# A fused attention and expert block: the last modulation chunk's sums moved between the up products of tile 0

## The chip, the cores and the metric

The kernel runs on one core of a Trainium2 chip. The time is that of the device for one launch, in microseconds (us). Engines: TensorE (PE) does matmuls and transposes, VectorE (DVE) and ScalarE (ACT) elementwise work, GpSimd (POOL) issues the gathers, SyncE (SP) issues the other DMAs. "PEld" is TensorE's loading of weights.

## The reference

One decoder block over 256 tokens of width 1024, float32:

```python
mod = (silu_c @ w_ada[l] + b_ada[l])[:, None, :]
shift1, scale1, gate1, shift2, scale2, gate2 = jnp.split(mod, 6, axis=-1)
h = rms_norm(x, norm1_g[l]) * (1.0 + scale1) + shift1
z = h @ w_in[l]              # q, k, v of two groups of 8 heads, and two merge gates
...
mixed = jax.nn.sigmoid(g_a) * (y_a @ w_up_fox[l]) + jax.nn.sigmoid(g_b) * (y_b @ w_up_moba[l])
x = x + gate1 * (mixed @ w_out[l])
h2 = rms_norm(x, norm2_g[l]) * (1.0 + scale2) + shift2
x = x + gate2 * peer_ffn(h2, w_peer_q[l], peer_sub_keys[l], peer_u[l], peer_v[l])
```

`peer_ffn` scores each token's 8 queries against sub-keys, chooses 16 experts for each head, gathers a row of `peer_u` and one of `peer_v` for each, and adds the `peer_v` rows with weights from a gelu of the `peer_u` dots. These gathers are 256 x 8 x 16 rows of 8 KB, 268 MB.

## The kernel before

Tokens lie on partitions, in two tiles of 128. Each engine runs its own program in the order in which it is written, and semaphores tie them together. Weights come in chunks of 2 MB into a ring of four places (`ring`, `NW`); the list `chunks` gives the order, and SP (`chunk(n)`, line 488 on) issues a chunk when the one that held its place has been read (`await_chunk_read`). Its last six are modulation chunks 10 and 11, up 0, up 1, out 0 and out 1 (with one gate chunk ahead of chunk 10). Out 0 takes the place of modulation chunk 10, out 1 that of chunk 11, up 0 that of chunk 9, and up 1 that of the last gate chunk, which is free when VectorE has made its last low part (`w_lo`, line 654).

The modulation row `mod` is made in 12 chunks of 512 columns (`("ada", n)`). For each, VectorE adds up 8 weight blocks times `silu` over partitions' own rows (`partials`, lines 636 and 639: 8 sums of 128x512), TensorE adds over the partitions with a matrix of ones (`ada_row`, line 1390: a row product), and ScalarE copies the result (`row_out`, line 1154) to `rows`. The sums of chunk n stand in half n % 2 of `wide`, which is also where the mixed rows of the up products go. Chunk 11 is the second half of gate 2, which is read only at a tile's end (`finish`).

The attention runs in 19 steps (`attention`, `ALL_STEPS`). Step u holds the logits of item u, the turning of the probabilities of item u - 2 (line 1535), the value product of item u - 3, and `between(u)`: some blocks of the gate product (`GATE_STEP`; lines 1436 to 1438), `ADA_STEP[u]` sums on VectorE, and, where `ADA_LATE` has the step, a row product. VectorE makes the score's maximum for a step ahead of its sums, and ScalarE the exponentials and scaled probabilities behind that.

Behind the attention come, for tile 0: the row product of chunk 11, four up products (`up(0, c, g)`, line 1561, four matmuls each, which are 8 half matmuls in the profile; VectorE multiplies each by its gate, lines 851 and 854), the turns of the mixed rows (`turn_wide`, line 1384; ScalarE copies each, line 1248), the output product in four parts of 256 columns (line 1576; parts 0 and 1 read out 0, parts 2 and 3 out 1; first over the first half of the rows, then over the second), the second norm, the queries (line 1595), the choice of the first 8 experts (`choose_first`), whose ids (line 925) let POOL issue the first gathers (line 590). Tile 1's up and output products lie among these. SP, behind the chunks, issues the second norm's gain row, the sub-keys, x, and the query weights (`peer_run`) of groups 0, 1, 2 and 3, two heads each.

PSUM has six banks, taken in the order of `psum_plan`: an item waits until the bank's holder of six items ago has been read.

```python
ADA_LATE = {3: 6, 6: 7, 10: 8, 14: 9, 16: 10}
ADA_STEP = (3, 3, 3, 3, 2, 2, 2, 2, 2, 2, 2, 2, 3, 3, 3, 3, 3, 3, 2)
```

Of the kernel before, what the change touches and what calls it, by code (L numbers as in the profile page):

```python
# [39 lines left out]
ADA = 12  # L40
ADA_FIRST = 4
# [12 lines left out]
ITEMS = [(t, g, p) for t in range(2) for g in range(2) for p in range(HEAD_PAIRS)]  # L54
ALL_STEPS = len(ITEMS) + LAG + 1

ADA_LATE = {3: 6, 6: 7, 10: 8, 14: 9, 16: 10}
ADA_LAST = 11
ADA_LATE_FIRST = min(ADA_LATE.values())
ADA_STEP = (3, 3, 3, 3, 2, 2, 2, 2, 2, 2, 2, 2, 3, 3, 3, 3, 3, 3, 2)  # L60

GATE_STEP = (2, 2, 2, 2, 2, 3, 3, 2, 2, 1, 1, 2, 1, 1, 1, 2, 2, 1, 0)

# [77 lines left out]
def psum_plan(tiles):  # L141

    items = [("xT", t, h) for t in range(tiles) for h in range(2)]
    items += z_order(tiles)
    for u in range(ALL_STEPS):
        for what, i in (("S", u), ("PT", u - LAG), ("y", u - LAG - 1)):
            if 0 <= i < len(ITEMS):
                items.append((what,) + ITEMS[i])
        if u in ADA_LATE:
            items.append(("ada", ADA_LATE[u]))  # L150
    items.append(("ada", ADA_LAST))
    items += [("up", 0, c, g) for c in range(2) for g in range(2)]
    items += [("mixT", 0, h) for h in range(2)]
    items += [("o", 0, q) for q in range(4)]
    items.append(("up", 1, 0, 0))
    items += [("h2T", 0, h) for h in range(2)]
    items += query_items(0, 0)
    items += [("up", 1, 1, 0), ("up", 1, 0, 1), ("up", 1, 1, 1)]
    items += [("mixT", 1, h) for h in range(2)]
    items += [("o", 1, q) for q in range(2)]  # L160
    later = [(SLOT["h2T1"], 0, [("h2T", 1, h) for h in range(2)])]
    for t in range(tiles):
        later += [(slot, 1, query_items(t, m)) for m, slot in enumerate(SLOT["queries"][t]) if slot is not None]
    for _, _, keys in sorted(later, key=lambda entry: entry[:2]):
        items += keys
    return {key: n for n, key in enumerate(items)}
# [7 lines left out]
def block_kernel(nc, x, small, b_ada, b_fgate, norm2_g, ada_t, in_t, up_t, out_t, peer_t, keys_t, peer_uv, out):  # L174
# [6 lines left out]
    slopes = [2.0 ** (-8.0 * (h + 1) / HEADS) for h in range(HEADS)]  # L181
    plan = psum_plan(TILES)
    assert sum(GATE_STEP) == NGATE * KD and len(GATE_STEP) == ALL_STEPS
    assert sum(ADA_STEP) == (ADA - ADA_LATE_FIRST) * KD and len(ADA_STEP) == ALL_STEPS
    assert TILES == 2 and KD == 8 and GW == 512 and NG * TOPK == ROWS

    chunks = [("ada", n) for n in range(ADA_FIRST)]
# [8 lines left out]
    with ExitStack() as ctx:  # L196
        def sb(name, shape, dt=F32):
            return ctx.enter_context(nc.sbuf_tensor(name, shape, dt))
# [51 lines left out]
        pf = flat[:, 640:640 + 4 * TOPK]  # L250

        sums = wide.rearrange("p (a n) -> p a n", a=2)
        yT = sb("yT", [P, TILES, 2, 4, P])
        dist_i = yT[:, 0, 0, :, :].rearrange("p b n -> p (b n)")[:, 0:T].bitcast(I32)
        qp = sb("qp", [P, 2, 2, P])
# [170 lines left out]
        def await_item(eng, key):  # L426

            if key in turned_no:
                eng.wait_ge(s_turned, turned_no[key] + 1)
            else:  # L430
                eng.wait_ge(s_item, plan[key] + 1)
# [56 lines left out]
        @block.sync  # L488
        def _(sp):
            def chunk(n):  # L490
                what, m = chunks[n]
                if n >= NW:
                    await_chunk_read(sp, n - NW)
                dst = ring[:, n % NW, :, :]
                src = {"ada": ada_t, "z": in_t, "up": up_t, "out": out_t}[what][m]
                sp.dma_start(dst, src).then_inc(s_chunk[n % NW], 16)

            def peer_run(m, r):
                first, last = peer_from[m][r:r + 2]
                sp.dma_start(peer_runs[m][r], peer_t[m, :, first:last, :]).then_inc(s_peer[m], 16)  # L500

            sp.dma_start(sm[:], small).then_inc(s_small, 16)
            sp.dma_start(x_sb[:], x[0].rearrange("(t p) d -> p t d", p=P)).then_inc(s_x, 16)
            for n in range(ADA_FIRST - 1):
                chunk(n)
            n, part = ADA_FIRST - 1, KD // 2
            sp.dma_start(ring[:, n, 0:part, :], ada_t[n, :, 0:part, :]).then_inc(s_ada_half, 16)
            sp.dma_start(ring[:, n, part:KD, :], ada_t[n, :, part:KD, :]).then_inc(s_chunk[n], 16)
            sp.wait_ge(s_zero, 2)
            for r, at in zip(MOD_ROW, (2, 3, 4, 5)):  # L510
                sp.dma_start(rows[0:1, r, :], b_ada[0:1, at * D:(at + 1) * D]).then_inc(s_bias, 16)
            for n in range(ADA_FIRST, len(chunks)):
                chunk(n)
            await_block(sp, NZ * KD - 1)
            sp.dma_start(g2_row, norm2_g[0].partition_broadcast(P)).then_inc(s_g2, 16)
            sp.dma_start(skT[:], keys_t).then_inc(s_keys, 16)
            await_item(sp, ("S", 1, 1, HEAD_PAIRS - 1))
            sp.dma_start(x_sb[:], x[0].rearrange("(t p) d -> p t d", p=P)).then_inc(s_x, 16)
            peer_run(0, 0)
            await_item(sp, ("y", 1, 1, HEAD_PAIRS - 1))  # L520
            for r in range(2):
                peer_run(1, r)
            await_item(sp, ("up", 0, 1, 1))
            for r in range(1, 4):
                peer_run(2, r)
            sp.wait_ge(s_norm2_row, 1)
            peer_run(2, 0)
            peer_run(3, 0)
            await_item(sp, ("up", 1, 1, 1))
            peer_run(3, 1)  # L530
            await_item(sp, ("qp", 1, 1))
            peer_run(3, 2)
            for t in range(TILES):
                for h in range(2):
                    cut = slice(h * HALF, (h + 1) * HALF)
                    sp.wait_ge(s_yrow, 2 * t + h + 1)
                    sp.dma_start(out[0, t * P:(t + 1) * P, cut], x_sb[:, t, cut]).then_inc(s_stored, 16)
            sp.wait_ge(s_stored, 32 * TILES)
# [61 lines left out]
        def _(dve):  # L600
# [22 lines left out]
            def partials(first, last):  # L623

                for j in range(first, last):
                    n, k = j // KD, j % KD
                    acc = sums[:, n % 2, :]
                    no = chunk_no["ada", n]
                    w = ring[:, no % NW, k, :]
                    if k == 0:  # L630
                        dve.wait_ge(s_chunk[no % NW], 16 * (no // NW + 1))
                        if n >= ADA_FIRST + 2:
                            await_item(dve, ("ada", n - 2))
                        r, h = (n - ADA_FIRST) // 2, n % 2
                        bias = rows[:, MOD_ROW[r], h * HALF:(h + 1) * HALF]
                        link(dve.scalar_tensor_tensor(out=acc, in0=w, scalar=silu[:, 0:1], in1=bias,
                                                      op0=ALU.mult, op1=ALU.add))
                        continue
                    ins = dve.scalar_tensor_tensor(out=acc, in0=w, scalar=silu[:, k:k + 1], in1=acc,  # L639
                                                   op0=ALU.mult, op1=ALU.add)  # L640
                    if k < KD - 1:
                        link(ins)
                    else:
                        ins.then_inc(s_acc, 1)
# [388 lines left out]
                dve.wait_ge(s_yrow, 2 * t + 2)  # L1033

            attention()
            await_item(dve, ("ada", ADA - 1))
            for c_ in range(2):
                for g in range(2):
                    up(0, c_, g)
            norm2_scale()  # L1040
            for n in range(4):
                out_part(0, n)
# [22 lines left out]
        def _(act):  # L1065
# [83 lines left out]
            def row_out(n):  # L1149

                key = ("ada", n)
                await_item(act, key)
                r, h = MOD_ROW[(n - ADA_FIRST) // 2], n % 2
                read(act.activation(rows[:, r, h * HALF:(h + 1) * HALF], bank(key)[:], ACT.Copy), key)
# [47 lines left out]
            def sigmoids(t):  # L1202
                act.wait_ge(s_gz, 4 * TILES)
                for c_ in range(2):
                    for g in range(2):
                        z = gates[:, t, 2 * g + c_, :]
                        act.activation(z, z, ACT.Sigmoid).then_inc(s_sigmoid, 1)
# [131 lines left out]
                    stage()  # L1339

            attention()
            row_out(ADA_LAST)
            sigmoids(0)
            sigmoids(1)
            for h in range(2):
                to_tT(0, "mixT", h)
            warm_root()
# [15 lines left out]
        def _(pe):  # L1363
# [23 lines left out]
            def ada_row(n):  # L1387

                pe.wait_ge(s_acc, n + 1)
                done(pe.matmul(fill(("ada", n))[:], ones[:], sums[:, n % 2, :], start=True, stop=True))  # L1390

            def ada_first(n):

# [234 lines left out]
                    ins.then_inc(s_added, 1)  # L1628

            attention()  # L1630
            ada_row(ADA_LAST)
            for n in range(4):
                up(0, n // 2, n % 2)
            turn_wide(0, 0)
            for n in range(2):
                out_part(0, n, (0,))
# [72 lines left out]
```

## Time and profile before

| what | value |
|---|---|
| median of 3 runs | 903.43 us (902.26 to 903.75) |
| the profiled execution | span 901.5 us, first to last instruction |
| busy: PE, DVE, ACT, POOL | 774.0, 613.4, 346.4, 286.3 us |
| DMA | 336.70 MB, mean 373 GB/s |
| mean granted clock of TensorE | 0.980 |

The span is the profiled execution's own time from its first to its last instruction; the runs' times also hold what lies around it. The times of the runs agree within 1.5 us. A slice of the page is a fortieth of the span, 22.5 us.

### The profile page before, as it was taken

Reading aid. Unit: us, or ns where it says so; the run is one execution under the profiler, and the core shown is the slowest. Engines: PE = TensorE matmul, PEld = TensorE weight load, DVE = VectorE, ACT = ScalarE, POOL = GpSimd, SP = SyncE. Lnnn points to the kernel's source line nnn. Section 1 sums busy time; section 2 is a strip of 40 time slices with the busy share of each in tenths; the row PEclk is TensorE's granted clock in tenths of the full one; section 3 lists DMA queues with packets and bytes.
Section 4 is the critical chain, followed back from the end, with each engine's and each line's share of the span. In section 5 each row is a group of like instructions: output and inputs, shape, how many; then the busy total and the mean of one; then the engine's idle time right before and its main releaser. Section 6 shows DMA issues by size and latency. Waiting matters only on the chain.

```text
span 901.5 us, 8445 instructions
## 1 busy us (share of the span) xinstructions
PE 774.0 (86%) x2526; PEld 417.5 (46%) x2526; DVE 613.4 (68%) x1420; ACT 346.4 (38%) x1027; POOL 286.3 (32%) x279
## 2 busy tenths in 40 slices
PE   4999999999999999999997778787777777777777
PEld 2477877667556566565652333233322233222232
DVE  6788798963587977848669788758744444444445
ACT  3458688872243342423423242322422222222222
POOL 4000000000244445453537344453343333333320
PEclk9999999999999999999999989999999999999999
DMA  9978454679399999999999999999999999999994
GB/s 374 422 268 293 165 206 190 251 308 406 109 376 423 418 421 422 416 422 422 420 421 422 421 422 419 422 422 421 423 420 423 420 422 421 421 422 421 422 421 202
DMA packets 44100, 336.70 MB, mean 373 GB/s; under 512 B 4884, under 2 KB 5012, under 8 KB 7320
## 3 DMA queue, kind: packets, MB, share of 16 engines
q0 software_dynamic: 37152, 268.45, 71.8%
q1 hardware_dynamic: 6888, 67.72, 19.1%
q8 instruction: 20, 0.33, 0.1%
q14 instruction: 24, 0.20, 0.1%
q10 hardware_dynamic: 16, 0.00, 0.0%
HBM read 335.11 MB, written 1.05 MB: 373 GB/s over the span
## 4 chain that ended last, share of the span: by engine, by line
PE 49%; DMA 36%; DVE 10%; ACT 3%; issue 2%; SPq 0%; DVEq 0%; ACTq 0%
DMA ring<-in_peer_uv,eid 28%; PE ps_y L1625 21%; PE bank L1595 6%; DMA rows<-in_peer_uv,eid 4%; DMA extra<-in_peer_uv,eid 4%; PE bank L1561 3%; DVE ring L1019 2%; PE bank L1436 2%; PE bank L1438 2%; PE bank L1437 2%; PE bank L1576 2%; PE ps_y L1436 1%; PE ps_y L1438 1%; PE ps_y L1437 1%; PE ps_y L1400 1%
## 5 line engine op out<-in xcount | busy, mean ns | idle before, releaser
L1625 PE MATMUL ps_y<-ring,diag 128*128 128x512 f32 x572 | 275.5, 621 | 57.5 <-ACT diag L1311 57.5
L590 POOL DMA_INDIRECT ring<-in_peer_uv,eid x142 | 156.4, 1102 | 419.8 <-DVE eid L925 228.3
L1019 DVE CUSTOM_DVE_ANT_0 ring<-ring,gates 128x1024 f32<-128x1024 f32 x143 | 173.3, 1225 | 100.4 <-DMA ring<-in_peer_uv,eid 99.7
L1625 PEld LDWEIGHTS ps_y<-ring,diag 128*128 128x128 f32 x572 | 109.4, 197 | 205.5 <-issue 118.8
L1299 ACT ACTIVATE mask<-mask 128x2 f32<-128x2 f32 (+1 forms) x132 | 26.7, 202 | 364.1 <-DVE mask L1019 364.0
L1311 ACT ACTIVATE diag<-ident,mask 128x128 f32<-128x128 f32 x256 | 87.3, 386 | 0.3
L1625 PE MATMUL ps_y<-rows,diag 128*128 128x512 f32 x136 | 63.6, 611 | 9.6 <-ACT diag L1311 9.6
L1304 ACT ACTIVATE mask<-g_sb,mask 128x1 f32<-128x1 f32 x256 | 61.9, 287 | 4.3
L1019 DVE CUSTOM_DVE_ANT_0 rows<-rows,gates 128x1024 f32<-128x1024 f32 x34 | 41.2, 1224 | 31.1 <-DMA rows<-in_peer_uv,eid 31.0
L654 DVE TENSOR_TENSOR w_lo<-ring,w_hi 128x512 fp32r<-128x512 f32 x76 | 50.7, 685 | 11.5 <-PE bank L1438 10.0
L1115 ACT ACTIVATE w_hi<-ring 128x512 fp32r<-128x512 f32 x76 | 45.5, 626 | 24.4 <-PE bank L1438 23.9
L1625 PE MATMUL ps_y<-kz,diag 128*128 128x512 f32 x88 | 40.2, 599 | 7.6 <-ACT diag L1311 7.6
L1625 PEld LDWEIGHTS ps_y<-rows,diag 128*128 128x128 f32 x136 | 25.8, 194 | 45.2 <-issue 26.9
L590 POOL DMA_INDIRECT rows<-in_peer_uv,eid x34 | 34.9, 1027 | 33.0 <-PE ps_y L1625 29.1
L639 DVE SCALAR_TENSOR_TENSOR rows<-ring,silu,rows 128x512 f32<-128x512 f32 x56 | 41.9, 749 | 1.1
L1625 PE MATMUL ps_y<-gates,diag 128*128 128x512 f32 x72 | 34.7, 604 | 8.3 <-ACT diag L1311 8.3
L1019 DVE CUSTOM_DVE_ANT_0 kz<-kz,gates 128x1024 f32<-128x1024 f32 x22 | 26.7, 1223 | 18.6 <-DMA kz<-in_peer_uv,eid 18.6
L1436 PE MATMUL bank<-w_hi,hT_hi 128*128 128x512 f32 x88 | 36.1, 410 | 0.0
L1438 PE MATMUL bank<-w_lo,hT_hi 128*128 128x512 f32 x88 | 34.3, 390 | 0.0
L1437 PE MATMUL bank<-w_hi,hT_lo 128*128 128x512 f32 x88 | 34.3, 390 | 0.0
L590 POOL DMA_INDIRECT kz<-in_peer_uv,eid x22 | 22.8, 1036 | 35.2 <-PE ps_y L1625 21.4
L1625 PE MATMUL ps_y<-spare,diag 128*128 128x512 f32 x52 | 25.2, 606 | 8.9 <-ACT diag L1311 7.6
(230 smaller groups left out, 1192.7 us busy)
## 6 DMA issues: line engine op xcount, KB each, us to landing
ring<-in_ada_t SPq DMA_DIRECT2D x11, 2048.0 KB, 9.7
ring<-in_in_t SPq DMA_DIRECT2D x10, 2048.0 KB, 10.3
ring<-in_up_t SPq DMA_DIRECT2D x2, 2048.0 KB, 8.7
ring<-in_out_t SPq DMA_DIRECT2D x2, 2048.0 KB, 13.7
ring<-in_peer_uv,eid POOLq DMA_INDIRECT x142, 28.9
x_sb<-in_x SPq DMA_DIRECT2D x2, 1024.0 KB, 12.1
ring<-in_ada_t SPq DMA_DIRECT2D x2, 1024.0 KB, 21.4
kz<-in_peer_t SPq DMA_DIRECT2D x1, 2048.0 KB, 23.4
```

What stands on the lines that cost most here:

```text
L590: pool.indirect_dma_start(uv_row(n), None, peer_uv, bass.IndirectOffsetOnAxis(ap=eid[:, n:n + 1], axis=0)).then_inc(s_uv[name], 16)
L639: ins = dve.scalar_tensor_tensor(out=acc, in0=w, scalar=silu[:, k:k + 1], in1=acc, op0=ALU.mult, op1=ALU.add)
L654: dve.tensor_tensor(w_lo[:, j % NLO, :], w, w_hi[:, j % NHI, :].bitcast(F32), ALU.subtract).then_inc(s_w_lo, 1)
L1019: dve.tensor_tensor_reduce(u_row(n), u_row(n), h2[:, n // P, :], 1.0, 0.0, ALU.mult, ALU.add, adot[:, at:at + 1]).then_inc(s_dot, 1)
L1115: act.activation(w_hi[:, j % NHI, :], ring[:, no % NW, k, :], ACT.Copy).then_inc(s_w_hi, 1)
L1304: act.activation(ew[:, c_:c_ + 1], g_sb[:, n:n + 1], ACT.Copy, scale=gel[:, c_:c_ + 1]).then_inc(s_ew, 1)
L1311: act.activation(diag[:, n % ND, :], ident[:], ACT.Copy, scale=ew[:, c_:c_ + 1]).then_inc(s_diag, 1)
L1436: pe.matmul(spot, hT_hi[:, k, at], hi, start=(k == 0), stop=False)
L1437: pe.matmul(spot, hT_lo[:, k, at], hi, start=False, stop=False)
L1438: ins = pe.matmul(spot, hT_hi[:, k, at], lo, start=False, stop=(k == KD - 1))
L1595: ins = pe.matmul(b[:, j * P:(j + 1) * P], peer_block(m // 2, k)[:, at:at + P], tT[:, t, k, :], start=(k == 0), stop=(k == KD - 1))
L1625: ins = pe.matmul(ps_y[:, cut], diag[:, n % ND, :], v_row(n)[:, cut], start=first, stop=last)
```

## The change

Chunk 11's eight sums leave steps 16 to 18 of the attention: VectorE now makes 3, 2 and 3 of them ahead of its first, second and third up step (`ADA_UP`), in `tmp[:, 1, :]` in place of a half of `wide` (`ada_sums`). TensorE makes the row product of chunk 11 behind the four up products, and ScalarE copies it behind the sigmoids. The other 40 sums are dealt out anew over the steps, and the row products of chunks 7 to 10 come at steps 7, 11, 15 and 18. VectorE's wait behind the attention is for chunk 10's row product. SP issues out 1 (whose place chunk 11 holds) behind the gain row, the sub-keys, x and the first query weights. In the PSUM plan chunk 11 stands behind the up products.

```diff
--- before.py
+++ after.py
@@ -54,10 +54,11 @@
 ITEMS = [(t, g, p) for t in range(2) for g in range(2) for p in range(HEAD_PAIRS)]
 ALL_STEPS = len(ITEMS) + LAG + 1
 
-ADA_LATE = {3: 6, 6: 7, 10: 8, 14: 9, 16: 10}
+ADA_LATE = {3: 6, 7: 7, 11: 8, 15: 9, 18: 10}
 ADA_LAST = 11
 ADA_LATE_FIRST = min(ADA_LATE.values())
-ADA_STEP = (3, 3, 3, 3, 2, 2, 2, 2, 2, 2, 2, 2, 3, 3, 3, 3, 3, 3, 2)
+ADA_STEP = (3, 3, 2, 2, 2, 2, 2, 2, 2, 2, 2, 2, 2, 2, 2, 2, 3, 3, 0)
+ADA_UP = (3, 2, 3)
 
 GATE_STEP = (2, 2, 2, 2, 2, 3, 3, 2, 2, 1, 1, 2, 1, 1, 1, 2, 2, 1, 0)
 
@@ -148,8 +149,8 @@
                 items.append((what,) + ITEMS[i])
         if u in ADA_LATE:
             items.append(("ada", ADA_LATE[u]))
+    items += [("up", 0, c, g) for c in range(2) for g in range(2)]
     items.append(("ada", ADA_LAST))
-    items += [("up", 0, c, g) for c in range(2) for g in range(2)]
     items += [("mixT", 0, h) for h in range(2)]
     items += [("o", 0, q) for q in range(4)]
     items.append(("up", 1, 0, 0))
@@ -181,7 +182,7 @@
     slopes = [2.0 ** (-8.0 * (h + 1) / HEADS) for h in range(HEADS)]
     plan = psum_plan(TILES)
     assert sum(GATE_STEP) == NGATE * KD and len(GATE_STEP) == ALL_STEPS
-    assert sum(ADA_STEP) == (ADA - ADA_LATE_FIRST) * KD and len(ADA_STEP) == ALL_STEPS
+    assert sum(ADA_STEP) + sum(ADA_UP) == (ADA - ADA_LATE_FIRST) * KD and len(ADA_STEP) == ALL_STEPS
     assert TILES == 2 and KD == 8 and GW == 512 and NG * TOPK == ROWS
 
     chunks = [("ada", n) for n in range(ADA_FIRST)]
@@ -250,6 +251,11 @@
         pf = flat[:, 640:640 + 4 * TOPK]
 
         sums = wide.rearrange("p (a n) -> p a n", a=2)
+
+        def ada_sums(n):
+
+            return tmp[:, 1, :] if n == ADA_LAST else sums[:, n % 2, :]
+
         yT = sb("yT", [P, TILES, 2, 4, P])
         dist_i = yT[:, 0, 0, :, :].rearrange("p b n -> p (b n)")[:, 0:T].bitcast(I32)
         qp = sb("qp", [P, 2, 2, P])
@@ -509,7 +515,7 @@
             sp.wait_ge(s_zero, 2)
             for r, at in zip(MOD_ROW, (2, 3, 4, 5)):
                 sp.dma_start(rows[0:1, r, :], b_ada[0:1, at * D:(at + 1) * D]).then_inc(s_bias, 16)
-            for n in range(ADA_FIRST, len(chunks)):
+            for n in range(ADA_FIRST, len(chunks) - 1):
                 chunk(n)
             await_block(sp, NZ * KD - 1)
             sp.dma_start(g2_row, norm2_g[0].partition_broadcast(P)).then_inc(s_g2, 16)
@@ -517,6 +523,7 @@
             await_item(sp, ("S", 1, 1, HEAD_PAIRS - 1))
             sp.dma_start(x_sb[:], x[0].rearrange("(t p) d -> p t d", p=P)).then_inc(s_x, 16)
             peer_run(0, 0)
+            chunk(len(chunks) - 1)
             await_item(sp, ("y", 1, 1, HEAD_PAIRS - 1))
             for r in range(2):
                 peer_run(1, r)
@@ -624,7 +631,7 @@
 
                 for j in range(first, last):
                     n, k = j // KD, j % KD
-                    acc = sums[:, n % 2, :]
+                    acc = ada_sums(n)
                     no = chunk_no["ada", n]
                     w = ring[:, no % NW, k, :]
                     if k == 0:
@@ -1033,10 +1040,13 @@
                 dve.wait_ge(s_yrow, 2 * t + 2)
 
             attention()
-            await_item(dve, ("ada", ADA - 1))
-            for c_ in range(2):
-                for g in range(2):
-                    up(0, c_, g)
+            await_item(dve, ("ada", ADA_LAST - 1))
+            done = ADA * KD - sum(ADA_UP)
+            for n in range(4):
+                if n < len(ADA_UP):
+                    partials(done, done + ADA_UP[n])
+                    done += ADA_UP[n]
+                up(0, n // 2, n % 2)
             norm2_scale()
             for n in range(4):
                 out_part(0, n)
@@ -1339,9 +1349,9 @@
                     stage()
 
             attention()
-            row_out(ADA_LAST)
             sigmoids(0)
             sigmoids(1)
+            row_out(ADA_LAST)
             for h in range(2):
                 to_tT(0, "mixT", h)
             warm_root()
@@ -1387,7 +1397,7 @@
             def ada_row(n):
 
                 pe.wait_ge(s_acc, n + 1)
-                done(pe.matmul(fill(("ada", n))[:], ones[:], sums[:, n % 2, :], start=True, stop=True))
+                done(pe.matmul(fill(("ada", n))[:], ones[:], ada_sums(n), start=True, stop=True))
 
             def ada_first(n):
 
@@ -1628,9 +1638,9 @@
                     ins.then_inc(s_added, 1)
 
             attention()
-            ada_row(ADA_LAST)
             for n in range(4):
                 up(0, n // 2, n % 2)
+            ada_row(ADA_LAST)
             turn_wide(0, 0)
             for n in range(2):
                 out_part(0, n, (0,))
```

VectorE, at the attention's end (from the last `w_lo` but one) and through tile 0's up steps. Before:

```order
L654 TENSOR_TENSOR w_lo<-ring,w_hi 128x512
L639 SCALAR_TENSOR_TENSOR rows<-ring,silu,rows 128x512 x3
L830 RECIPROCAL rsum<-rsum 128x2
L654 TENSOR_TENSOR w_lo<-ring,w_hi 128x512
L636 SCALAR_TENSOR_TENSOR rows<-ring,silu,rows 128x512
L639 SCALAR_TENSOR_TENSOR rows<-ring,silu,rows 128x512 x7
L851 TENSOR_TENSOR rows<-gates,bank 128x512
L851 TENSOR_TENSOR tmp<-gates,bank 128x512
L854 TENSOR_TENSOR rows<-rows,tmp 128x512
L851 TENSOR_TENSOR rows<-gates,bank 128x512
L851 TENSOR_TENSOR tmp<-gates,bank 128x512
L854 TENSOR_TENSOR rows<-rows,tmp 128x512
```

and with the change (lines 643 and 646 are the sums, 858 and 861 the up steps):

```order
L661 TENSOR_TENSOR w_lo<-ring,w_hi 128x512
L646 SCALAR_TENSOR_TENSOR rows<-ring,silu,rows 128x512 x6
L643 SCALAR_TENSOR_TENSOR tmp<-ring,silu,rows 128x512
L646 SCALAR_TENSOR_TENSOR tmp<-ring,silu,tmp 128x512 x2
L858 TENSOR_TENSOR rows<-gates,bank 128x512
L646 SCALAR_TENSOR_TENSOR tmp<-ring,silu,tmp 128x512 x2
L858 TENSOR_TENSOR tmp<-gates,bank 128x512
L861 TENSOR_TENSOR rows<-rows,tmp 128x512
L646 SCALAR_TENSOR_TENSOR tmp<-ring,silu,tmp 128x512 x3
L858 TENSOR_TENSOR rows<-gates,bank 128x512
L858 TENSOR_TENSOR tmp<-gates,bank 128x512
L861 TENSOR_TENSOR rows<-rows,tmp 128x512
```

The 8 sums behind the last low part are 6, the other two being earlier; chunk 11's, in `tmp`, stand between the up steps.

TensorE, from the last value product of the attention to the second turn of the mixed rows. Before:

```order
L1543 MATMUL bank<-spare,v_sb 128x256 x2
L1390 MATMUL bank<-rows,ones 128x512
L1561 MATMUL bank<-ring,yT 128x512 x16
L1384 MATMUL bank<-ident,rows 128x128 x4
L1576 MATMUL bank<-ring,tT 128x256 x8
L1384 MATMUL bank<-ident,rows 128x128 x4
```

and with the change (lines 1553, 1400, 1571, 1394 and 1586 are the former 1543, 1390, 1561, 1384 and 1576):

```order
L1553 MATMUL bank<-spare,v_sb 128x256 x2
L1400 MATMUL bank<-rows,ones 128x512
L1571 MATMUL bank<-ring,yT 128x512 x16
L1400 MATMUL bank<-tmp,ones 128x512
L1394 MATMUL bank<-ident,rows 128x128 x4
L1586 MATMUL bank<-ring,tT 128x256 x8
L1394 MATMUL bank<-ident,rows 128x128 x4
```

The product ahead of the ups is now that of chunk 10, and that of chunk 11 (from `tmp`) stands ahead of the first turn.

SP, its queue of DMAs from the up weights on. Before:

```order
L496 DMA ring<-in_up_t 128x4096 x2
L496 DMA ring<-in_out_t 128x4096 x2
L515 DMA extra<-in_norm_g 128x1024
L516 DMA skT<-in_keys_t 128x2048
L518 DMA x_sb<-in_x 128x2x1024
L500 DMA kz<-in_peer_t 128x4096
L500 DMA v_sb<-in_peer_t 128x2048
L500 DMA spare<-in_peer_t 128x2048
```

and with the change:

```order
L502 DMA ring<-in_up_t 128x4096 x2
L502 DMA ring<-in_out_t 128x4096
L521 DMA extra<-in_norm_g 128x1024
L522 DMA skT<-in_keys_t 128x2048
L524 DMA x_sb<-in_x 128x2x1024
L506 DMA kz<-in_peer_t 128x4096
L502 DMA ring<-in_out_t 128x4096
L506 DMA v_sb<-in_peer_t 128x2048
L506 DMA spare<-in_peer_t 128x2048
```

The second output weights stand behind four other transfers and ahead of group 1's query weights (`v_sb`, `spare`).

## Rows read from the trace of the kernel before

**Rows 1.** The page: busy us and share of each engine, DMA rate by slice

```profile
PE 774.0 (86%) x2526; PEld 417.5 (46%) x2526; DVE 613.4 (68%) x1420; ACT 346.4 (38%) x1027; POOL 286.3 (32%) x279
...
GB/s 374 422 268 293 165 206 190 251 308 406 109 376 423 418 421 422 416 422 422 420 421 422 421 422 419 422 422 421 423 420 423 420 422 421 421 422 421 422 421 202
```

**Rows 2.** Page and POOL's timeline: DMA queue of the gathers, first gather

```profile
q0 software_dynamic: 37152, 268.45, 71.8%
```

```profile
239.46 1.11 POOL L590 DMA_INDIRECT ring<-in_peer_uv,eid  x1 [228.28 <-DVE eid L925]
```

**Rows 3.** Windows: us; busy of PE, PEld, DVE, ACT, POOL; clock; DMA share; GB/s

```profile
193.20:208.00 14.80, 14.80 (x37) 6.62 (x36) 2.75 (x4) 6.69 (x12) 0.00 (x0) 1.00 1.00 408
...
208.00:229.00 21.00, 20.22 (x90) 15.41 (x88) 10.91 (x25) 5.49 (x14) 0.00 (x0) 1.00 0.84 346
...
229.00:246.00 17.00, 15.14 (x68) 9.38 (x68) 7.58 (x28) 2.06 (x6) 3.80 (x4) 1.00 0.28 98
```

**Rows 4.** TensorE's waits in the attention, and its rows at three of them

```profile
PE bank L1535 <- ACT score L1226: 2.2, 3, 1.2
```

```profile
157.73 0.63 PE L1535 MATMUL bank<-ident,score 128*128 128x128 f32 x4 [0.64 <-ACT score L1226]
...
158.65 1.02 PE L1390 MATMUL bank<-rows,ones 128*128 128x512 f32 x2
...
161.99 0.60 PE L1535 MATMUL bank<-ident,score 128*128 128x128 f32 x4
...
175.95 0.63 PE L1535 MATMUL bank<-ident,score 128*128 128x128 f32 x4 [1.17 <-ACT score L1226]
```

**Rows 5.** VectorE's timeline: start us, us, line, tiles, idle before

```profile
170.05 2.32 DVE L639 SCALAR_TENSOR_TENSOR rows<-ring,silu,rows 128x512 f32<-128x512 f32 x3
...
185.46 0.67 DVE L654 TENSOR_TENSOR w_lo<-ring,w_hi 128x512 fp32r<-128x512 f32 x1
...
186.82 5.47 DVE L639 SCALAR_TENSOR_TENSOR rows<-ring,silu,rows 128x512 f32<-128x512 f32 x7
...
197.75 0.69 DVE L851 TENSOR_TENSOR rows<-gates,bank 128x512 f32<-128x512 f32 x1 [5.45 <-PE bank L1561]
```

**Rows 6.** Chain from 190 us, then TensorE's timeline behind the up products

```profile
194.22 13.73 PE bank L1561 x32
...
213.30 10.36 PE bank L1576 x48
```

```profile
193.20 1.02 PE L1390 MATMUL bank<-rows,ones 128*128 128x512 f32 x2
...
194.06 13.90 PE L1561 MATMUL bank<-ring,yT 128*128 128x512 f32 x32
...
209.17 3.69 PE L1576 MATMUL bank<-ring,tT 128*128 128x256 f32 x16 [0.78 <-ACT tT L1248]
```

**Rows 7.** ScalarE's timeline: probabilities of step 9, copy of the turned rows

```profile
160.91 0.90 ACT L1226 ACTIVATE score<-score,rsum 128x256 f32<-128x256 f32 x2
...
208.43 0.60 ACT L1248 ACTIVATE tT<-bank 128x512 f32<-128x512 f32 x1 [8.00 <-PE bank L1384]
```

**Rows 8.** SP's timeline, then DMA issues of 175, 186.1, 192.3, 194.1 (us to landing)

```profile
186.15 0.33 SPq L496 DMA_DIRECT2D ring<-in_up_t  x1
...
192.33 0.33 SPq L496 DMA_DIRECT2D ring<-in_out_t  x1
...
194.15 0.49 SPq L500 DMA_DIRECT2D kz<-in_peer_t  x1
```

```profile
ring<-in_up_t SPq DMA_DIRECT2D x1, 2048.0 KB, 7.7
```

```profile
ring<-in_up_t SPq DMA_DIRECT2D x1, 2048.0 KB, 9.7
```

```profile
ring<-in_out_t SPq DMA_DIRECT2D x1, 2048.0 KB, 13.3
```

```profile
kz<-in_peer_t SPq DMA_DIRECT2D x1, 2048.0 KB, 23.4
```

## The prediction

> **What bounds the kernel now.** I read the page first: the busy shares and the 40 slices [rows 1]. TensorE is busy 86% of the span, but from the gathers on (from the thirteenth slice on, 270 us) the DMA engines move some 421 GB/s in every slice but the last, and no slice has over 423. Those 27 slices of 22.5 us hold 256 MB of the 268 MB that the gathers bring [rows 2]: whatever comes later at their start comes later at the end. The first gather is issued at 239.46 us [rows 2], and until 270 the next ones wait for places in the ring that tile 1's products of TensorE read. Nothing in the diff touches this part, so **the end moves by what the first gathers and those products move**, one for one. Both hang on TensorE, the first gather by the experts of tile 0: the windows [rows 3] show it busy 14.80 of the 14.80 us from 193.2, then 20.22 of 21.00 and 15.14 of 17.00. So I look at what TensorE does, or waits for, between step 0 of the attention (113 us) and 239 us.
>
> Inside the attention its waits are few. The list has three for the scaled probabilities, 2.2 us together, the longest 1.2 [rows 4]. The last sum of chunk 11 ends at 192.29 us (186.82 + 5.47), and TensorE begins the row product at 193.20 without a wait [rows 5, 6]. So the sums of chunk 11 are not what TensorE waits for today; VectorE idles 5.45 us behind them.
>
> **The row product.** It takes 0.86 us of TensorE (193.20 to 194.06) [rows 6]. The change takes it from ahead of tile 0's four up products and puts it behind them, ahead of the turn of the mixed rows. TensorE is busy all the way, so it is -0.86 at the front and +0.86 at the back: 0. On ScalarE its copy (128x512, 0.60 us like the one at 208.43 [rows 7]) now comes just ahead of the copy of the turned rows. The turn lies in the 0.48 us from the ups' end (194.22 + 13.73 = 207.95) to 208.43, so the copy is held up by 0.60 - 0.48 = 0.12 us, with the hand-over some 0.15, and TensorE waits for it already (0.78 us before its first output product [rows 6]): **+0.15**.
>
> **The eight sums between the up products.** 8 x 0.75 = 6.0 us of VectorE. An up product takes 13.73 / 4 = 3.43 us of TensorE, VectorE's share of it is 0.69 or 1.38 us [rows 5, 6], and the ups start 0.86 earlier, at 193.2. Three sums end at 195.5, ahead of the first product (196.6); its multiply ends at 197.4, two sums at 198.9, ahead of the second product (200.1), which is through at 201.5; three sums end at 203.8, a little after the third product (203.5), and the fourth is at 206.9. VectorE is then level again, and the row product at 206.9 finds its sums made. Cost 0; the cover is what VectorE waits for these products today, 5.45 us ahead of the first alone.
>
> **The sums in the attention.** Steps 2, 3, 12, 13, 14 and 15 have 2 instead of 3, step 18 none, and row products 7, 8, 9 and 10 come at steps 7, 11, 15 and 18 instead of 6, 10, 14 and 16. Two things meet.
> - At 175.95 TensorE waits 1.17 us for probabilities of step 12, behind VectorE's three sums at 170.05 (2.32 us) [rows 4, 5]. One sum less: -0.76.
> - The row product at 158.65 sits in the shadow of VectorE today: the next transpose starts at 161.99, and the probabilities for it were ready at 160.91 + 0.90 = 161.81 [rows 4, 7], from a VectorE that had no gap. With this product moved to step 11, TensorE comes 0.86 earlier, waits about 0.85, and has the product after it. +0.85, which also makes step 12 late.
> I take these as cancelling (+0.1), and another 0.1 back at step 4, where one sum of step 2 is gone: **0**. Bounds: all 2.2 us of waits vanish, or the 0.86 stays: -2.2 to +0.9.
>
> **The second output weights (out 1).** This is the part that I expect to decide. Today they are issued at 192.33 and land 13.3 us later, at 205.6 [rows 8]. TensorE first wants them at 213.30, in the third output part (the chain's 48 half products behind the second turn [rows 6]). Slack 7.7 us. Now they wait for chunk 11's last sum, 203.8, so issue 203.9, and on the SP queue they stand behind the norm row, the keys, x and the first query weights (2 MB). Today out 1 goes ahead of those four.
>
> What they queue behind is what counts. A 2 MB load alone lands in 7.7 us, one with others behind it in 9.7, and the first query weights, issued at 194.15 at the end of a filled queue, took 23.4, until 217.55 [rows 8]. Between the issue of up 1 (186.15) and 217.55 seven transfers passed back to back: up 1, out 0, out 1, norm row, keys, x, query weights, in 31.4 us. The changed order holds the same seven, out 1 last, and the queue stays full: out 0 is issued at about 189.0, when the last sum of chunk 10 is done, before up 1 has landed, and the four behind it by 193; out 1 joins at 203.9, while the query weights still run (to about 208). So out 1 lands 31.4 us after up 1's issue. Up 1 waits for the last w_lo of the gates, at 185.46 today [rows 5]. Four sums fewer are ahead of it (-3.0), against 0.85 of lateness from step 12 and some 0.35 of waiting for logits: 184.3. Landing 184.3 + 31.4 = **215.7**.
> TensorE wants it at 213.30 + 0.15 = 213.45. A wait of **2.3 us**, and nothing beside it: the remaining output parts, the norm and tile 0's queries all come behind in TensorE's order. Ends: by bytes alone the seven (four of 2.1 MB, two of 1.05, one of 0.52: 11.0 MB) take 26.1 us at the 421 GB/s of the page, and 2.7 more as a lone load does (7.7 - 2.1 / 0.421), which gives 213.1, no wait; up 1 no earlier than today gives 217.6, a wait of 4.1. I take 2.3, since the nearest row is the one with the same bytes in the queue.
>
> The Trainium skill (DMA: Bandwidth & Descriptors, "Anatomy of one DMA") has a transfer cost about 2.0 us and bytes over 436 GB/s, which makes 6.8 us for 2 MB. The trace's lone load has 7.7. By that alone out 1 would be there at 210.7 and the change would cost nothing. The same page ("Queues, rings and completion order") has each engine take the descriptors of a ring in order; the 23.4 us of the query weights agrees with that, and it is why I go by the queue.
>
> The query weights of group 1 and the later ones now stand behind out 1 on SP. The first group's are in earlier than today and are first used in tile 0's queries, in the window from 229 us [rows 3]; the rest is used after 260. The queue is through by some 228 as today, ahead of the first gather: 0.
>
> **Sum:** 0 + 0.15 + 0 + 0 + 2.3 = +2.45 us on the profiled span of 901.5 us, 903.95. The median of the runs shown, 903.43, stands 1.9 above that span, for what lies outside the first and last instruction; with it 903.4 + 2.45 = **905.9 us**.
>
> **Rivals.**
> 1. *The load is in time.* The queue drains faster than I have it, or out 1 takes only the lone 7.7 us from 203.9: 211.6, before 213.45. Then +0.15: 903.6. For it: today's data moved by 217.55 includes part of what came behind. Against it: 23.4 us.
> 2. *Faster: the attention's waits go.* The place is the transposes of the probabilities, the price the 2.2 us of TensorE's waits; it needs VectorE, 3.0 us lighter, to have probabilities ready at steps 10 to 14 although row product 8 no longer covers step 11, and out 1 in time. It decides when the wait of 1.17 shrinks by over 0.85, what the product costs. -2.2 + 0.15: 901.4. For it: the longest of the waits has VectorE's sums ahead of it. Against: at 157.73 the wait is a loop from TensorE's own logits through VectorE and ScalarE, with no sum changed in it.
> 3. *Worse.* Row product 8's 0.86 stays, up 1 is no earlier: wait 4.1, so +0.15 + 0.86 + 4.1 = +5.1: 908.5.
> 4. *The order is not what it says.* It is: the orders of VectorE, TensorE and SP show the moves. What could fall away is only that out 1 is later, if the sums were early; with 203.8 it isn't. Part of 1.
>
> **How the numbers follow.** A measurement of this kernel tells about 0.2% (1.8 us) from no change; the runs shown spread 1.5 us. Forecast 0.53, in time 0.24, faster 0.12, worse 0.11. Within the forecast the wait is 0 to 4; about an eighth of its chance has one under 1.6 and counts as no change. Slower 0.46 + 0.11 = 0.57, same 0.24 + 0.07 = 0.31, faster 0.12. The range takes in "in time" with a run's spread (902.8) and most of the way to "worse" (907.8), leaving out the faster case and the far end: about 2 in 10.
>
> **What the changed profile would show.** Right: SP issues out 1 at about 204, 11 to 12 us later; it takes some 12 us to land; TensorE has a new wait of about 2 us for ring in the output products after the second turn, released by a DMA; the first gather comes at about 242. Ups starting near 193.2 with VectorE never the releaser. The wait of 1.17 at the transposes is about half, and one of some 0.8 is new at the transpose of step 11. Wrong: out 1 lands before 213, or the attention ends over 1 us earlier or later than 193.2, or the first gather moves and the end doesn't.

## The result, and the profile after

| | before | changed |
|---|---|---|
| median of 6 runs | 903.23 us (902.11 to 903.75) | 905.66 us (905.07 to 907.03) |
| span of the profiled execution | 901.5 us | 903.3 us |
| first gather issued | 239.46 us | 241.35 us |

The ratio is 1.0034, 95% interval 1.0024 to 1.0044: 2.2 to 4.0 us slower; the medians stand 2.4 apart. The changed kernel's profiled execution took 905.07 us, the shortest of its six.

Line numbers are up by 7 on VectorE and 10 on TensorE and ScalarE (one less in some experiments, and up by 1 alone in experiment 3): 1571 are the up products, 1400 the row products, 1586 the output products, 1545 the transposes, 858 the up steps, 646 the sums. TensorE's timeline behind the attention, which answers to [rows 6]:

```profile
192.90 13.90 PE L1571 MATMUL bank<-ring,yT 128*128 128x512 f32 x32
...
206.63 1.02 PE L1400 MATMUL bank<-tmp,ones 128*128 128x512 f32 x2
...
208.92 3.69 PE L1586 MATMUL bank<-ring,tT 128*128 128x256 f32 x16 [0.83 <-ACT tT L1258]
...
212.45 0.60 PE L1394 MATMUL bank<-ident,rows 128*128 128x128 f32 x4
...
214.93 10.63 PE L1586 MATMUL bank<-ring,tT 128*128 128x256 f32 x48 [1.88 <-DMA ring<-in_out_t]
...
225.40 4.46 PE L1571 MATMUL bank<-ring,yT 128*128 128x512 f32 x10
```

The up products start at 192.90, 1.16 earlier; the row product of chunk 11 stands behind them, at 206.63; the first output product still waits for ScalarE (0.83 us, before 0.78). New is 1.88 us ahead of the 48 half products, and the releaser is the load of out 1. The same three rows before:

```profile
212.70 0.60 PE L1384 MATMUL bank<-ident,rows 128*128 128x128 f32 x4
...
213.14 10.53 PE L1576 MATMUL bank<-ring,tT 128*128 128x256 f32 x48
...
223.50 4.46 PE L1561 MATMUL bank<-ring,yT 128*128 128x512 f32 x10
```

From the start of the second turn to that of the half products it was 0.44 us and is 2.48, so the wait costs 2.04 us from start to start; the half products themselves take 0.11 more (10.36 became 10.47 to the next row).

SP's timeline and the landings, which answer to [rows 8]:

```profile
184.06 0.33 SPq L502 DMA_DIRECT2D ring<-in_up_t  x1
...
188.67 0.33 SPq L502 DMA_DIRECT2D ring<-in_out_t  x1
...
192.74 0.51 SPq L506 DMA_DIRECT2D kz<-in_peer_t  x1
...
203.83 0.33 SPq L502 DMA_DIRECT2D ring<-in_out_t  x1
```

```profile
ring<-in_up_t SPq DMA_DIRECT2D x1, 2048.0 KB, 9.3
...
kz<-in_peer_t SPq DMA_DIRECT2D x1, 2048.0 KB, 17.3
...
ring<-in_out_t SPq DMA_DIRECT2D x1, 2048.0 KB, 11.1
```

Up 1 is issued at 184.06, 2.1 us earlier, and lands in 9.3 us. Out 1 is issued at 203.83 and lands 11.1 later, at 214.9, 30.9 us after up 1's issue. The query weights ahead of it took 17.3, until 210.0. POOL's first gather follows 1.89 us later than in [rows 2]:

```profile
241.35 1.11 POOL L597 DMA_INDIRECT ring<-in_peer_uv,eid  x1 [230.15 <-DVE eid L932]
```

VectorE's timeline, which answers to [rows 5], has the sums of chunk 11 between the up steps:

```profile
193.10 0.75 DVE L643 SCALAR_TENSOR_TENSOR tmp<-ring,silu,rows 128x512 f32<-128x512 f32 x1 [4.47 <-PE bank L1400]
...
196.59 0.69 DVE L858 TENSOR_TENSOR rows<-gates,bank 128x512 f32<-128x512 f32 x1 [1.16 <-PE bank L1571]
...
201.47 2.33 DVE L646 SCALAR_TENSOR_TENSOR tmp<-ring,silu,tmp 128x512 f32<-128x512 f32 x3
...
203.72 0.68 DVE L858 TENSOR_TENSOR rows<-gates,bank 128x512 f32<-128x512 f32 x1
...
206.89 0.69 DVE L858 TENSOR_TENSOR tmp<-gates,bank 128x512 f32<-128x512 f32 x1 [2.49 <-issue]
```

It waits 1.16 us for the first up product, with three sums made, and is level again at the fourth. The transposes of the attention, which answer to [rows 4]:

```profile
157.25 0.63 PE L1545 MATMUL bank<-ident,score 128*128 128x128 f32 x4 [0.64 <-ACT score L1236]
...
161.59 0.63 PE L1545 MATMUL bank<-ident,score 128*128 128x128 f32 x4 [0.79 <-ACT score L1236]
...
163.15 1.02 PE L1400 MATMUL bank<-rows,ones 128*128 128x512 f32 x2
...
175.65 0.63 PE L1545 MATMUL bank<-ident,score 128*128 128x128 f32 x4 [0.40 <-ACT score L1236]
```

The wait of 1.17 us at step 12's probabilities is 0.40, and one of 0.79 is new at step 11, ahead of row product 8 (163.15). ScalarE had those probabilities at 160.55 + 0.89 = 161.44:

```profile
160.55 0.89 ACT L1236 ACTIVATE score<-score,rsum 128x256 f32<-128x256 f32 x2
```

Profiles differ by up to 1.3 us in when the attention starts (step 0's logits at 110.4 to 111.7 us, which is ahead of all that is changed here). So what follows counts from there. The row of them, before and in the changed kernel:

```profile
111.67 0.59 PE L1520 MATMUL bank<-kz,x_sb 128*128 128x256 f32 x2
```

```profile
111.54 0.59 PE L1530 MATMUL bank<-kz,x_sb 128*128 128x256 f32 x2
```

From step 0's logits to the first gather it is 239.46 - 111.67 = 127.8 us before and 241.35 - 111.54 = 129.8 in the changed kernel: +2.0. From there to the end of the span it is 789.8 and 791.8 us: +1.9.

### The profile page after: what moved, and what is told of

Its sections match the earlier page's. It is cut to its first block, busy times and chain, and to the rows that moved or that the text cites. A ratio compares the mean times of both kernels' runs of the same rounds, so it can differ in the third digit from the quotient of the medians.

```text
span 903.3 us, 8446 instructions
## 1 busy us (share of the span) xinstructions
PE 772.2 (85%) x2526; PEld 416.4 (46%) x2526; DVE 613.6 (68%) x1420; ACT 346.6 (38%) x1027; POOL 286.8 (32%) x279
## 4 chain that ended last, share of the span: by engine, by line
PE 45%; DMA 37%; DVE 11%; ACT 3%; issue 3%; POOL 1%; SPq 0%; DVEq 0%; ACTq 0%
DMA ring<-in_peer_uv,eid 26%; PE ps_y L1635 19%; DMA rows<-in_peer_uv,eid 6%; PE bank L1605 5%; DMA extra<-in_peer_uv,eid 4%; DVE ring L1026 3%; PE bank L1571 2%; PE bank L1446 2%; PE bank L1448 2%; PE bank L1447 2%; PE ps_y L1446 1%; PE ps_y L1448 1%; DMA ring<-in_out_t 1%; PE ps_y L1447 1%; PE bank L1586 1%
## 5 line engine op out<-in xcount | busy, mean ns | idle before, releaser
L1635 PE MATMUL ps_y<-ring,diag 128*128 128x512 f32 x572 | 272.6, 615 | 55.1 <-ACT diag L1321 54.0
L597 POOL DMA_INDIRECT ring<-in_peer_uv,eid x142 | 152.7, 1075 | 417.9 <-DVE eid L932 230.1
L661 DVE TENSOR_TENSOR w_lo<-ring,w_hi 128x512 fp32r<-128x512 f32 x76 | 50.7, 685 | 11.6 <-PE bank L1448 10.1
L646 DVE SCALAR_TENSOR_TENSOR rows<-ring,silu,rows 128x512 f32<-128x512 f32 x49 | 36.7, 749 | 0.9
L1279 ACT ACTIVATE qp<-bank 128x256 f32<-128x256 f32 x16 | 6.1, 383 | 75.7 <-PE bank L1605 67.1
## 6 DMA issues: line engine op xcount, KB each, us to landing
kz<-in_peer_t SPq DMA_DIRECT2D x1, 2048.0 KB, 17.3
```

What stands on the lines that cost most here:

```text
L597: pool.indirect_dma_start(uv_row(n), None, peer_uv, bass.IndirectOffsetOnAxis(ap=eid[:, n:n + 1], axis=0)).then_inc(s_uv[name], 16)
L661: dve.tensor_tensor(w_lo[:, j % NLO, :], w, w_hi[:, j % NHI, :].bitcast(F32), ALU.subtract).then_inc(s_w_lo, 1)
L1635: ins = pe.matmul(ps_y[:, cut], diag[:, n % ND, :], v_row(n)[:, cut], start=first, stop=last)
```

## Experiments

All are timed against the kernel before. "From step 0" is the stretch from step 0's logits to the first gather, against 127.8.

| kernel | median, before beside it | ratio (95%) | from step 0 |
|---|---|---|---|
| changed | 905.66, 903.23 | 1.0034 (1.0024 to 1.0044) | +2.0 |
| 1: out 1 ahead of query weights | 903.29, 902.35 | 1.0006 (0.9997 to 1.0014) | 0.0 |
| 2: old DMA order | 902.13, 902.35 | 0.9999 (0.9991 to 1.0008) | -0.2 |
| 3: before, out 1 late | 908.40, 902.35 | 1.0057 (1.0041 to 1.0073) | +7.0 |
| 4: out 1 later still | 912.07, 902.35 | 1.0111 (1.0097 to 1.0126) | +10.0 |
| 5: table of steps | 901.68, 902.55 | 0.9986 (0.9977 to 0.9995) | -0.8 |
| 6: and product in the gap | 901.34, 902.55 | 0.9984 (0.9975 to 0.9993) | -1.7 |
| 7: product in the gap, DMA order kept | 907.18, 902.55 | 1.0047 (1.0034 to 1.0061) | +4.3 |

The theory is the prediction's: out 1 is late because it stands at the end of a filled queue, and the end of the kernel follows. The first rival: a late issue alone does it.

### 1. Out 1 ahead of the first query weights

```diff
             sp.dma_start(x_sb[:], x[0].rearrange("(t p) d -> p t d", p=P)).then_inc(s_x, 16)
-            peer_run(0, 0)
             chunk(len(chunks) - 1)
+            peer_run(0, 0)
```

> The changed kernel with one swap on SP: out 1 is issued ahead of the first query weights (2 MB), not behind them. Queue theory: out 1 is still issued at about 203.8, when chunk 11's last sum is made, but gain row, keys and x are through by then (some 204), so it has the engines to itself, lands in the 7.7 us of a lone load, at 211.5, before TensorE's want at 213.05. TensorE's wait of 1.88 us at the output products is gone, the first gather is at about 239.4, and the time is 1.9 us under the changed kernel's (about 903.5, the kernel before plus 0.2). The query weights land near 219, well before 229. Rival, late issue alone: what hurts is the issue at 203.8 and not the queue; then the landing stays 11.1 us behind the issue, at 214.9, and the time at 905.7.

TensorE's 48 half products and out 1's landing:

```profile
211.79 10.53 PE L1586 MATMUL bank<-ring,tT 128*128 128x256 f32 x48
```

```profile
ring<-in_out_t SPq DMA_DIRECT2D x1, 2048.0 KB, 7.8
```

Out 1 was issued at 202.73, 92.36 us after step 0's logits and so as late as in the changed kernel (203.83 - 111.54 = 92.29). It landed in 7.8 us, and the wait is gone with 3.3 us less from issue to landing. The time is the kernel before's within its interval. So what the change lost comes of the 2 MB ahead of out 1 in the queue, and not of the late issue.

### 2. The sums between the up products, with the old DMA order

```diff
-            for n in range(ADA_FIRST, len(chunks) - 1):
+            for n in range(ADA_FIRST, len(chunks)):
...
             peer_run(0, 0)
-            chunk(len(chunks) - 1)
```

> The changed kernel with SP's old order: out 1 ahead of gain row, keys, x and query weights, so that SP stands at out 1 until 203.8 and the four come behind. Queue theory: out 1 lands alone, at 211.5; gain row, keys and x follow by 213, 215.5 and 218, against VectorE's first use of x at about 218.5; query weights by 223, against 229. Time as the kernel before, -0.3 to +0.5 us; a wait for x of up to 1 us is possible. Rival: SP's standing there costs more than the change did, because x or the gain row come late: over 905.7.

```profile
217.63 0.42 DVE L871 TENSOR_TENSOR tmp<-bank,rows 128x256 f32<-128x256 f32 x1 [3.85 <-DMA x_sb<-in_x]
```

VectorE's first use of x now has x as its releaser. But it comes 5.64 us after the start of the 48 half products (211.99), where it came 5.44 after it in experiment 1 (211.79 to 217.23): 0.2 us late, made good by the next part. The stretch is 0.2 us shorter than before. The sums between the up products, the row product behind them and the new table together cost nothing and gain nothing that the runs show (0.09% less to 0.08% more). All of the change's loss that shows is at out 1.

### 3. The kernel before with out 1 late, alone

```diff
-            for n in range(ADA_FIRST, len(chunks)):
+            for n in range(ADA_FIRST, len(chunks) - 1):
...
             peer_run(0, 0)
+            chunk(len(chunks) - 1)
```

> The kernel before with one move alone: out 1 is issued behind the first query weights; all sums and row products stay. Its sums are made by 192.3, so it is issued at about 194.5. Queue theory: the same seven transfers are in the queue, out 1 last, so it lands when the query weights did, at 217.5, 23 us behind its issue, and TensorE waits 4.2 us from 213.3: +4.2 us, about 907.4. Rival, late issue alone: issued at 194.5 it lands by 206 to 209 and nothing changes (903.2).

```profile
216.15 13.27 PE L1577 MATMUL bank<-ring,tT 128*128 128x256 f32 x48 [4.01 <-DMA ring<-in_out_t]
```

```profile
ring<-in_out_t SPq DMA_DIRECT2D x1, 2048.0 KB, 22.9
```

Out 1, issued at 193.21, took 22.9 us, where 23 was expected by the queue and 12 to 15 by a late issue; the wait is 4.01, where 4.2 was expected. But the time is 6 us up by the medians, not 4.2, and the stretch 7.0. The row says where: the 48 half products take 13.27 us, not the 10.53 of [rows 6]. The windows of this kernel tell why (after the clock, which is the number behind the engines' busy times, come DMA share and GB/s):

```profile
214.00:216.00 2.00, 0.00 (x0) 0.00 (x0) 0.00 (x0) 0.28 (x2) 0.00 (x0) 0.68 0.98 410
...
216.00:218.00 2.00, 1.85 (x4) 1.51 (x5) 0.00 (x0) 0.00 (x0) 0.00 (x0) 0.50 0.99 412
...
220.00:221.00 1.00, 1.00 (x3) 0.74 (x3) 0.00 (x0) 0.00 (x0) 0.00 (x0) 0.50 1.17 447
...
222.00:223.00 1.00, 1.00 (x7) 0.87 (x5) 0.00 (x0) 0.00 (x0) 0.00 (x0) 1.00 0.97 401
```

TensorE was idle from 212.14 to 216.15, its granted clock fell to 0.50 (1.2 GHz) while it waited, and stayed there until some 221.5. The products behind the wait cost 2.7 us more. The six runs of this kernel lie from 904.35 to 909.51 us, wider than any other here, and the profiled one (908.72) is of the upper ones; The lowest is 2.0 us over the median of the kernel before, less than this wait alone; since only one of the six was profiled, what was shorter there is not shown.

### 4. Out 1 behind group 1's weights too

```diff
             peer_run(0, 0)
-            chunk(len(chunks) - 1)
             await_item(sp, ("y", 1, 1, HEAD_PAIRS - 1))
             for r in range(2):
                 peer_run(1, r)
+            chunk(len(chunks) - 1)
```

> The changed kernel with out 1 behind the query weights of group 1 as well (2 MB more ahead of it). It is issued at some 204 as SP does not wait for more. Queue theory: one 2 MB load more ahead of it is 4.9 us more: landing at about 216 to 220 (group 1's are issued at about 193.5 now, right behind the first query weights, and end by 213; then out 1 at 204 behind them lands at 218 to 220), TensorE waits 5 to 7 us, and the end moves one for one: 4 to 5 us over the changed kernel, about 910. Rival: the end does not follow the first gathers one for one, as the DMA engines catch up later: first gather 5 us later, time less than 3 us over the changed kernel's.

```profile
218.79 13.66 PE L1586 MATMUL bank<-ring,tT 128*128 128x256 f32 x48 [6.78 <-DMA ring<-in_out_t]
```

The wait is 6.78 us, and the half products take 13.66: 4.9 + 3.0 over the changed kernel's 1.88 and 10.63, which makes 7.9, and the stretch is 8.0 longer (+10.0 against +2.0). From step 0 to the end of the span it is 7.9 us longer (799.6 against 791.8). By the medians, each against the kernel before beside it, the time is 9.7 - 2.4 = 7.3 us over the changed kernel's. The forecast of 4 to 5 left out the clock; that the end follows the first gather held. The rival (under 3 us) is out.

### 5. The table of steps

On top of experiment 1. Row products 7, 8 and 9 go back to their old steps, where VectorE's sums allow it with 3 in steps 0 to 3 and 2 after that.

```diff
-ADA_LATE = {3: 6, 7: 7, 11: 8, 15: 9, 18: 10}
+ADA_LATE = {3: 6, 6: 7, 10: 8, 14: 9, 18: 10}
-ADA_STEP = (3, 3, 2, 2, 2, 2, 2, 2, 2, 2, 2, 2, 2, 2, 2, 2, 3, 3, 0)
+ADA_STEP = (3, 3, 3, 3, 2, 2, 2, 2, 2, 2, 2, 2, 2, 2, 2, 2, 2, 2, 0)
```

> The kernel with out 1 ahead of the query weights, and the steps' table changed: row products 7, 8 and 9 back at steps 6, 10 and 14, chunk 10's at 18, and 3 sums in steps 0 to 3, 2 in steps 4 to 17. Exchange theory: the wait of 0.79 us that the change made at the transpose of step 11 is gone, since row product 8 lies in VectorE's shadow again, and the wait of 1.17 at step 12's probabilities stays cut to about 0.4: the up products start 0.4 to 0.8 us earlier against the rest of the attention, time 0.5 us under the kernel with the swap alone. Rival: row products' places are indifferent, since TensorE is busy all the way: same time.

```profile
157.63 0.63 PE L1545 MATMUL bank<-ident,score 128*128 128x128 f32 x4 [0.64 <-ACT score L1236]
...
161.89 0.60 PE L1545 MATMUL bank<-ident,score 128*128 128x128 f32 x4
...
175.06 0.63 PE L1545 MATMUL bank<-ident,score 128*128 128x128 f32 x4 [0.40 <-ACT score L1236]
```

The wait at step 11 (161.89) is gone, that at step 12's probabilities stays at 0.40, and from step 0 to the up products it is 80.7 us, against 81.4 in experiment 1 and 82.4 before (0.86 of that is chunk 11's row product, which stood ahead of them). The edit moves three row products and some sums; that the gain is row product 8's rests on its being the wait of step 11 that went. The stretch to the first gather is 0.8 us under experiment 1's. The time is 0.05 to 0.23% under the kernel before: this is a version that beats both kernels, by little. By the ratios it is 0.20% (1.8 us) under experiment 1, where 0.5 us was expected and the stretch has 0.8; no row explains the rest.

### 6. Chunk 11's row product in the gap behind the first turn

On top of experiment 5. PSUM's plan and ScalarE's copy move alike.

```diff
-            ada_row(ADA_LAST)
             turn_wide(0, 0)
+            ada_row(ADA_LAST)
```

> The kernel before this one, with chunk 11's row product put behind the first turn of the mixed rows, in front of the output products, and its copy on ScalarE behind the copy of that turn. TensorE waits 0.83 us there for ScalarE's copy, so the product of 0.86 us costs nothing: the wait is gone, output products 0.8 us earlier, and 0.8 us less in the time: 1.3 us under the swap alone, some 0.1% under the kernel before. Rival: something else is late there, and the time stays.

```profile
205.48 1.02 PE L1399 MATMUL bank<-tmp,ones 128*128 128x512 f32 x2
...
206.42 3.69 PE L1585 MATMUL bank<-ring,tT 128*128 128x256 f32 x16
...
210.39 10.53 PE L1585 MATMUL bank<-ring,tT 128*128 128x256 f32 x48
```

TensorE's wait of 0.83 us ahead of the output products is gone (the row at 206.42 has none), and the stretch is 0.9 us shorter than experiment 5's. The time, 901.34 against 901.68, doesn't tell the two apart: their intervals are 0.18% wide and overlap. Faster than the kernel before by 0.07 to 0.25% is what the runs show; the last 0.9 us, where 0.8 was expected in the time, is seen in the profile alone.

### 7. The same move with out 1 behind the query weights

The changed kernel with experiment 6's edit alone.

> The changed kernel (out 1 behind the query weights) with chunk 11's row product behind the first turn alone. TensorE wants out 1 0.8 us earlier, out 1 lands when it did, so the wait grows from 1.9 to 2.7 us and the time stays the changed kernel's (before plus 2.4): a gain ahead of a wait for a load is not a gain. The waits of 4.0 and 6.8 us were followed by a granted clock of 0.50 for some us, the wait of 1.9 was not; this one lies between. If the clock halves here too, the 48 half products take some 13.3 us, not 10.5, and the time is 2.5 to 3 us over the changed kernel's.

```profile
214.40 12.31 PE L1585 MATMUL bank<-ring,tT 128*128 128x256 f32 x48 [3.33 <-DMA ring<-in_out_t]
```

```profile
214.00:216.00 2.00, 1.60 (x4) 1.33 (x5) 0.00 (x0) 0.00 (x0) 0.00 (x0) 0.62 0.98 410
...
216.00:218.00 2.00, 2.00 (x6) 1.55 (x6) 0.00 (x0) 0.00 (x0) 0.00 (x0) 0.52 1.02 418
...
218.00:220.00 2.00, 2.00 (x11) 1.77 (x10) 0.00 (x0) 0.00 (x0) 0.00 (x0) 1.00 1.03 398
```

A gain ahead of a wait gave nothing back. TensorE came 0.9 us earlier, out 1 took 11.6 us, the wait was 3.33 us, and this time the clock fell, to 0.62 and 0.52 in two windows; the half products took 12.31 us. The stretch is 2.3 us longer than the changed kernel's, near the 2.5 to 3 expected if the clock falls. The time is 0.34 to 0.61% over the kernel before, and by the point estimates 0.13% over the changed one; their intervals overlap, so that the times alone don't tell the two apart. The wait came out longer than the 2.7 expected: from step 0 out 1 lands 0.6 us later than in the changed kernel (104.0 against 103.4). The query weights ahead of it do so too (99.1 against 98.5), so this arose ahead of out 1 in the queue; why is open.

## Why the prediction held

- **What bounds the end.** Held. From step 0 to the first gather it was 2.0 us longer, from step 0 to the end of the span 1.9, and experiment 4 moved both by far more, together (8.0 and 7.9 over the changed kernel).
- **The row product moved: 0, and +0.15 on ScalarE.** The first held; of the second the profile shows 0.05 (the wait of 0.78 became 0.83).
- **The eight sums.** Every time forecast for VectorE, from 195.5 to 206.9, held within 0.2 us, at a cost of 0 (experiment 2). TensorE's row product stood at 206.63, where 206.9 was forecast.
- **The sums in the attention: 0.** Both halves are in the profile, as said: 1.17 became 0.40 (forecast -0.76), and 0.79 was new at step 11 (forecast 0.85). By the rows from step 0 the up products came 1.03 earlier, of which 0.86 is the product moved away: -0.17, where I had 0. Experiment 5 takes the two apart and gets the 0.7 to 0.8 back.
- **Out 1.** Issue 203.83 (forecast 203.9), landing 214.9 (215.7), want 213.05 (213.45), wait 1.88 (2.3). The wait was sized 0.4 too large: the landing came 0.8 early (up 1's issue 0.2 of it, 30.9 us and not 31.4 behind that the rest), the want 0.4 early. What it cost is nearer the forecast, 2.04 + 0.11 = 2.15 us, as the rows above have it. Experiments 1 and 3 settle the mechanism. The estimate of 6.8 us that the prediction sets beside its queue is 0.9 to 1.0 low even for a load with little ahead of it (7.7 in [rows 8], 7.8 in experiment 1). The Trainium skill (DMA: Bandwidth & Descriptors, "Queues, rings and completion order") has each engine consume a ring's descriptors in order; the 22.9 us behind the filled queue and the 7.8 with the queue nearly drained agree with it.
- **The sum** was +2.45. The medians have +2.4, the ratio +3.1 (2.2 to 4.0), the profile's stretch +2.0. By the profile the terms are -0.17 (sums and their row products), +0.05 (ScalarE) and +2.15 (out 1), which makes the stretch's +2.0; the forecast's were some 0.4 too large together. That the median fits to 0.3 us is partly luck: the rest between 2.0 and the runs' 2.4 to 3.1 isn't explained by any row.
- **What was missed.** The "worse" rival priced a wait of 4.1 us at 4.1. Experiment 3 had a wait of 4.01 and paid 2.7 more for the clock. The range would not have held that case (experiment 3's 0.57% is 5.1 us, its medians 6.0). The profile before had this price. Behind the first gathers, where the transfers set the pace, TensorE has nine waits of 2.26 to 4.67 us ahead of products of 128x512, and behind each its granted clock is at 0.50. The shortest of them, and the same place in the changed kernel:

```profile
752.65 5.40 PE L1625 MATMUL ps_y<-rows,diag 128*128 128x512 f32 x8 [2.26 <-ACT diag L1311]
```

```profile
754.41 3.70 PE L1635 MATMUL ps_y<-rows,diag 128*128 128x512 f32 x8 [2.26 <-ACT diag L1321]
```

The eight products take 1.7 us more where the clock fell: it is at 0.50 from 754 to 756 us in the kernel before, and at 1.00 from 754 to 758 us in the changed one. The prediction took its wait of 2.3 us at 2.3, with nothing for the clock in the sum or in any rival.

## What to carry to other kernels

In these runs a load's price was set by what stood ahead of it in its queue when it was issued: take from the trace the time from the first of the same transfers to the last one's landing, and ask who wants it first. When a step that holds a buffer is made later, look at the load that waits for the buffer, then at the transfers that the load now follows; here one swap of two lines gave back all of the loss that the runs show. And before filling one engine's idle time with work, see whether that idle time is the cover of something else: a row product of 0.86 us that lay in VectorE's shadow cost some 0.8 once it was moved out, as the wait that it had filled came back.

## What the hardware showed that was not expected

TensorE's clock can make a wait dearer than its length. A wait of 1.88 us ahead of the 48 half products left the clock at 1.00:

```profile
214.00:216.00 2.00, 1.07 (x5) 0.96 (x6) 0.00 (x0) 1.19 (x2) 0.00 (x0) 1.00 0.99 414
...
216.00:218.00 2.00, 2.00 (x11) 1.77 (x10) 0.00 (x0) 0.00 (x0) 0.00 (x0) 1.00 1.00 416
```

(10.63 us for the products). One of 3.33 us was followed by a clock at 0.62 and 0.52 for some 4 us (12.31), one of 4.01 us by 0.50 (13.27), one of 6.78 us by 0.50 (13.66). The dense products that came next paid 1.8 to 3.1 us. But the length of the wait alone does not decide. The pair of rows above has the same wait of 2.26 us ahead of the same eight products, once with the clock down and once not. Two more such rows, of experiments 4 and 6:

```profile
463.14 3.06 PE L1635 MATMUL ps_y<-extra,diag 128*128 128x512 f32 x4 [2.00 <-ACT diag L1321]
```

```profile
554.07 3.70 PE L1634 MATMUL ps_y<-ring,diag 128*128 128x512 f32 x8 [3.10 <-ACT diag L1320]
```

Behind the 2.00 us the clock fell to 0.50, and four products took 3.06 us, not 1.98; behind the 3.10 us it stayed at 1.00. In the nine traces, from step 0 on, TensorE's waits of 2.0 to 3.3 us are found with either level behind them, and all those of 3.6 us and more with 0.50. So the changed kernel's 1.88 us was near the range where it can go either way. Whether the clock fell in some of its runs that were not profiled is not shown.
